# Down products of both layers of a conv-FFN by Strassen's seven products, summed in PSUM and by GpSimd and VectorE

### Which function is being tuned?

```python
def conv_ffn(h, w_up, conv_w, w_down):
    a = dwconv_centred(h @ w_up, conv_w)
    val, gate = jnp.split(a, 2, axis=-1)
    return (val * jax.nn.silu(gate)) @ w_down
...
        x = x + g2 * conv_ffn(hf, w_up[l], conv_w[l], w_down[l])
        if not last:
            hcf = modulate(rms_norm(xc, norm_ffn[l]), csh2, csc2)
            xc = xc + cg2 * conv_ffn(hcf, w_up[l], conv_w[l], w_down[l])
    return rms_norm(x, norm_final)
```

### What was edited?

The 1024 output features of the down product are four strips of 256, and the 2816 input features two halves of 11 tiles (DK). A strip with the tokens in two halves is a 2 by 2 block product, done with seven products of 11 matmuls (P1 to P7) in place of eight. GpSimd forms the weight sums S1 to S4, partly in place in the ring, and two of the sums of `hid` (X1, X3); VectorE forms X2 and X4. P6 is accumulated in PSUM on top of P1 after ScalarE has copied P1 out, and P7 on top of P6 after the next copy; VectorE adds copies and banks to `xT`. Layer 0 does all four strips so, layer 1 three, and its fourth by plain products. The ring holds two strips of 2816 KB in place of four of 1408 KB. The late weights come in 48 loads of 512 KB in place of 24 of 1024 KB, placed anew between the strips. The sums lie over tables that layer 1 needs, and GpSimd loads these again after layer 0's down product.

```diff
-            ring.stage(f"down{l}", 4, FT * 128, 2, [1] * 4)
+            ring.stage(f"down{l}", 2, FT * 256, 2, [2] * 2, at=1024)
+            ring.hold(0, 1024)
...
-            LATE_LOADS = (0, 0, 0, 0, 5, 9, 13, 16, 24)
+            LATE_LOADS = (0, 0, 18, 28, 48)
...
+                def w_dn(j, t):
+                    s, c = strip(f"down{l}", j, FT), (2 * t + j) * 256
+                    return [(s[:, k0:k0 + DK, :], wk["w_down_2"][l][:, k0:k0 + DK, c:c + 256]) for k0 in (0, DK)]
+                ring.fill(sp, f"down{l}", w_dn, late_loads if l == 0 else lambda n: None)
...
+        DN_ORDER = ("P5", "P1", "P2", "P4", "P6", "P3", "P7")
+        DN_LAST = ("P1", "P2", "P6", "P4", "P7", "P5", "P3")
...
-            for j in range(4):
-                ring.wait_loaded(pe, name, j, 0)
-                wj = strip(name, j, FT)
-                for k in range(FT):
...
-            for part, lo, hi in halves(l):
-                for j in range(4):
...
+        def dn_region(s, name, hw):
+            bank, part = {"P1": (0, 0), "P6": (0, 0), "P7": (0, 0), "P2": (1, 0), "P3": (1, 1), "P5": (2, 0), "P4": (2, 1)}[name]
+            if s == 3 and name in ("P3", "P5"):
+                bank = 3 - s % 2 * 4
+            return ps[:, s % 2 * 4 + bank, part * hw:part * hw + hw]
...
+            def product(s, which, left, right, between=lambda k: None):
+                for k in range(DK):
+                    between(k)
+                    mm = PE.matmul(dn_region(s, which, hw), left(k), right(k), start=k == 0 and which not in ("P6", "P7"),
+                                   stop=k == DK - 1, skip_group_check=which in ("P6", "P7"))
+                return mm
+            def seven(s):
+                j, t = s % 2, s // 2
+                a11, a12, a21, a22 = dn_parts(l, s)
+                first = lambda k: S1_dn[:, k, :] if k < 8 else S1_dn_rest[:, k - 8, :]
+                last = s == 3
+                done = 4 * l + s
+                ring.wait_loaded(pe, name, j, t)
+                if s == 0:
+                    pe.wait_ge(c_ready, FT * l + FT - 1)
+                elif s == 1:
+                    pe.wait_ge(c_ready, FT * (l + 1))
+                else:
+                    pe.wait_ge(x_added, x_part(l, "down", "_a", 2 * (s - 2)))
+                for idx, which in enumerate(DN_LAST if last else DN_ORDER):
+                    if (s, idx) in late_sums:
+                        late_sum_tensor(pe, late_sums[s, idx])
+                    if (s, idx) in late_turns:
+                        late_turn_tensor(pe, late_turns[s, idx])
+                    if which == "P5":
+                        pe.wait_ge(dn_s1, done + 1)
+                        pe.wait_ge(dn_t1, DK * (l + 1))
+                        mm = product(s, which, first, lambda k: X1_dn[:, k, 0:hw])
+                        mm.then_inc(dn_five, 1)
+                    elif which == "P1":
+                        if s == 0:
+                            pe.wait_ge(hid_ready, raised(FT * l + DK))
+                        product(s, which, lambda k: a11[:, k, :], lambda k: hid[:, k, a]).then_inc(dn_one, 1)
+                    elif which == "P2":
+                        product(s, which, lambda k: a12[:, k, :], lambda k: hid[:, DK + k, a],
+                                (lambda k: pe.wait_ge(hid_ready, raised(FT * l + DK + k + 1))) if s == 0 else lambda k: None).then_inc(dn_two, 1)
+                    elif which == "P4":
+                        pe.wait_ge(dn_t4, l + 1)
+                        mm = product(s, which, lambda k: a22[:, k, :], lambda k: X4_dn[:, k, 0:hw])
+                    elif which == "P6":
+                        pe.wait_ge(dn_one_kept, done + 1)
+                        pe.wait_ge(dn_s2, done + 1)
+                        pe.wait_ge(dn_t2, l + 1)
+                        product(s, which, (lambda k: a11[:, k, :]) if last else first, lambda k: X2_dn[:, k, 0:hw]).then_inc(dn_six, 1)
+                    elif which == "P7":
+                        pe.wait_ge(dn_six_kept, done + 1)
+                        pe.wait_ge(dn_s3, done + 1)
+                        pe.wait_ge(dn_t3, DK * (l + 1))
+                        mm = product(s, which, lambda k: a21[:, k, :], lambda k: dn_third(l)[:, k, :])
+                        if last:
+                            mm.then_inc(dn_half, 1)
+                    else:
+                        if last:
+                            pe.wait_ge(x_added, x_part(l, "down", "_a", 7))
+                            quarters_tensor(pe, "mix1_a", lambda k: hT[:, k, 0:CTX], CTX)
+                        pe.wait_ge(dn_s4, done + 1)
+                        mm = product(s, which, lambda k: a12[:, k, :], lambda k: hid[:, DK + k, b],
+                                     (lambda k: whole_tensor(pe, "mix1_a", CTX) if k == 5 else None) if last else lambda k: None)
                 strip_used(mm)
...
+            def plain(s):
+                ring.wait_loaded(pe, name, s % 2, s // 2)
+                wj = strip(name, s % 2, FT)
+                pe.wait_ge(x_added, x_part(l, "down", "_a", 2 * (s - 2)))
+                for part, lo, hi in halves(l):
+                    for m in range(2):
+                        for k in range(FT):
+                            if part == "_b" and m == 0 and k == 12:
+                                pe.wait_ge(x_added, x_part(l, "down", "_a", 7))
+                                quarters_tensor(pe, "final_a", lambda k: hT[:, k, 0:128], 128)
+                            if part == "_b" and m == 1 and k == 4:
+                                whole_tensor(pe, "final_a", hi - lo)
+                            mm = PE.matmul(ps[:, (4 if part == "_a" else 6) + m, 0:hi - lo], wj[:, k, m * 128:m * 128 + 128],
+                                           hid[:, k, lo:hi], start=k == 0, stop=k == FT - 1)
+                        if part == "_a" or m == 0:
+                            mm.then_inc(dn_half, 1)
+                strip_used(mm)
...
+            def one(s):
+                act.wait_ge(dn_one, 4 * l + s + 1)
+                if s == 0:
+                    act.wait_ge(hid_ready, raised(FT * (l + 1)))
+                elif s >= 2:
+                    act.wait_ge(x_added, x_part(l, "down", "_a", 2 * (s - 2)))
+                S.activation(dn_kept(s, "P1", hw), dn_region(s, "P1", hw), ACT.Copy).then_inc(dn_one_kept, 1)
+            def six(s):
+                act.wait_ge(dn_six, 4 * l + s + 1)
+                S.activation(dn_kept(s, "P6", hw), dn_region(s, "P6", hw), ACT.Copy).then_inc(dn_six_kept, 1)
...
+                if f == FT + 1:
+                    dve.wait_ge(dn_t1, DK * (l + 1))
+                    dve.wait_ge(hid_ready, raised(FT * l + FT - 1))
+                    V.tensor_tensor(X2_dn[:, 0:DK - 1, 0:hw], hid[:, DK:FT - 1, hw:n], X1_dn[:, 0:DK - 1, 0:hw], ALU.subtract)
                 if f >= 2:
                     hidden(f - 2)
+            dve.wait_ge(hid_ready, raised(FT * l + FT))
+            V.tensor_tensor(X2_dn[:, DK - 1, 0:hw], hid[:, FT - 1, hw:n], X1_dn[:, DK - 1, 0:hw], ALU.subtract).then_inc(dn_t2, 1)
+            dve.wait_ge(dn_t2, l + 1)
+            V.tensor_tensor(X4_dn[:, :, 0:hw], hid[:, DK:FT, 0:hw], X2_dn[:, :, 0:hw], ALU.subtract).then_inc(dn_t4, 1)
...
+        def down_vector(dve, st, l, late):
+            if l == 0:
+                late_pieces(dve, late, 0, 10)
+                dn_gather(dve, st, l, 0)
+                late_pieces(dve, late, 10, 16)
+                late_add(dve, 0)
+                late_pieces(dve, late, 16, 20)
+                dn_gather(dve, st, l, 1)
+                late_add(dve, 1)
+                late_pieces(dve, late, 20, 34)
+                late_add(dve, 2)
+                dn_gather(dve, st, l, 2)
+                late_pieces(dve, late, 34, 40)
+                late_add(dve, 3)
+                late_pieces(dve, late, 40, 48)
+            else:
+                for s in range(3):
+                    dn_gather(dve, st, l, s)
...
+        def dn_turned_pool(pool, l, f):
+            hw = (T - CTX * l) // 2
+            pool.wait_ge(hid_ready, raised(FT * l + f + 1))
+            if f < DK:
+                nc.gpsimd.tensor_tensor(X1_dn[:, f, 0:hw], hid[:, f, hw:2 * hw], hid[:, f, 0:hw], ALU.subtract).then_inc(dn_t1, 1)
+                return
+            k = f - DK
+            pool.wait_ge(dn_t1, DK * l + k + 1)
+            nc.gpsimd.tensor_tensor(dn_third(l)[:, k, :], hid[:, f, hw:2 * hw], hid[:, k, hw:2 * hw], ALU.subtract).then_inc(dn_t3, 1)
+        def dn_first_pool(pool, l, s):
+            a11, _, a21, a22 = dn_parts(l, s)
+            ring.wait_loaded(pool, f"down{l}", s % 2, s // 2)
+            if s:
+                pool.wait_ge(dn_six, 4 * l + s)
+                pool.wait_ge(dn_s4, 4 * l + s)
+            nc.gpsimd.tensor_tensor(S1_dn, a21[:, 0:8], a22[:, 0:8], ALU.add)
+            nc.gpsimd.tensor_tensor(S1_dn_rest, a21[:, 8:DK], a22[:, 8:DK], ALU.add).then_inc(dn_s1, 1)
```

(198 more changed lines are left out.)

74 lines of the change are left out of this document (35 added, 39 removed).

### Where does the old version spend its time?

How to read it: one execution, slowest core, us unless ns; L and a number is a source line. 1 busy time by engine, 2 the same in 40 slices (tenths; PEclk the granted TensorE clock), 3 DMA queues, 4 the chain that set the end, 5 groups by cost and what they waited for, 6 DMA issues and landing times.

```text
span 2443.3 us, 35466 instructions
## 1 busy us (share of the span) xinstructions
PE 2376.7 (97%) x14596; PEld 1923.0 (79%) x14596; DVE 1333.1 (55%) x2256; ACT 598.6 (25%) x1203; POOL 349.0 (14%) x250
## 2 busy tenths in 40 slices
PE   7999999999999899999999999999999998999999
PEld 3588888888885688668867778788884786999988
DVE  3176887887777142441273332466668336437951
ACT  3133333233322032342251001311120023112211
POOL 0012212122110100000102111022210000322310
PEclk9999999999999999999999999999999999999999
DMA  9433233323260525205301222233348541555662
GB/s 370 171 125 122 70 119 120 114 75 137 87 188 3 159 70 140 67 1 134 90 18 52 86 86 87 69 87 87 87 135 291 177 138 35 155 156 153 166 171 65
DMA packets 320818, 284.86 MB, mean 117 GB/s; under 512 B 27329, under 2 KB 300361, under 8 KB 320185
## 3 DMA queue, kind: packets, MB, share of 16 engines
q1 hardware_dynamic: 319002, 279.08, 37.2%
q0 software_dynamic: 1216, 3.93, 0.4%
q10 hardware_dynamic: 479, 0.13, 0.0%
HBM read 279.98 MB, written 3.15 MB: 116 GB/s over the span
## 4 chain that ended last, share of the span: by engine, by line
PE 86%; DVE 8%; DMA 2%; ACT 1%; issue 1%; SPq 1%; ACTq 0%; DVEq 0%
PE ps L806 14%; PE ps L1586 12%; PE ps L1499 8%; PE ps L1697 5%; PE ps L868 5%; PE ps L1682 4%; PE ps L1553 3%; PE ps L1532 3%; PE ps L921 3%; PE ps L1011 2%; PE ps L859 2%; PE ps L1029 2%; PE ps L1103 2%; DVE arena L2685 2%; PE ps L1324 2%; PE ps L1784 2%
## 5 line engine op out<-in xcount | busy, mean ns | idle before, releaser
L806 PE MATMUL ps<-hT,ring_mem 128*128 128x256 f32 x672 | 161.0, 382 | 0.0
L806 PE MATMUL ps<-xT,ring_mem 128*128 128x256 f32 x672 | 158.7, 379 | 0.0
L806 PEld LDWEIGHTS ps<-hT,ring_mem 128*128 128x128 f32 x672 | 125.4, 190 | 20.3 <-issue 3.3
L806 PEld LDWEIGHTS ps<-xT,ring_mem 128*128 128x128 f32 x672 | 127.7, 190 | 17.4
L1586 PE MATMUL ps<-hT,arena 128*128 128x256 f32 (+1 forms) x704 | 133.2, 334 | 6.9 <-ACT hT L565 6.9
L468 DVE RECIPROCAL rstd<-root 128x256 f32<-128x256 f32 (+2 forms) x17 | 28.2, 1659 | 199.3 <-ACT root L441 198.2
L1586 PE MATMUL ps<-arena 128*128 128x256 f32 (+1 forms) x704 | 130.5, 329 | 0.0
L1586 PEld LDWEIGHTS ps<-hT,arena 128*128 128x128 f32 x704 | 112.6, 196 | 17.2 <-issue 7.5
L1586 PE MATMUL ps<-hT,ring_mem 128*128 128x256 f32 (+1 forms) x704 | 123.0, 327 | 0.0
L1682 PE MATMUL ps<-arena,ring_mem 128*128 128x512 f32 (+1 forms) x352 | 116.9, 492 | 2.1 <-DVE arena L2695 2.0
L1697 PE MATMUL ps<-arena,ring_mem 128*128 128x256 f32 (+1 forms) x704 | 118.2, 328 | 0.0
(11 more groups left out here) (347 smaller groups left out, 4651.2 us busy)
## 6 DMA issues: line engine op xcount, KB each, us to landing
ring_mem<-in_w_up_dram SPq DMA_DIRECT2D x88, 512.0 KB, 5.1
ring_mem<-in_hg_w_in_dram SPq DMA_DIRECT2D x40, 1024.0 KB, 5.1
ring_mem<-in_w_in_dram SPq DMA_DIRECT2D x30, 1024.0 KB, 5.4
ring_mem<-in_w_mod_dram SPq DMA_DIRECT2D x12, 2048.0 KB, 7.6
arena<-in_w_mod_dram SPq DMA_DIRECT2D x24, 1024.0 KB, 5.5
ring_mem<-in_w_down_dram SPq DMA_DIRECT2D x16, 1408.0 KB, 7.2
ring_mem<-in_ada_w_dram SPq DMA_DIRECT2D x8, 2048.0 KB, 7.6
ring_mem<-in_mla_w_in_dram SPq DMA_DIRECT2D x9, 1024.0 KB, 5.3
```

What stands on the lines that cost most here:

```text
L806: mm = PE.matmul(dst, left[:, k, :], right[:, k, :], start=k == 0, stop=k == 3)
```

### How fast was the old version?

| | |
|---|---|
| median of 3 runs | 2448.04 us (2442.82 to 2448.75) |
| span of the profiled execution | 2443.3 us |
| PE busy | 2376.7 us (97%) |
| DVE busy | 1333.1 us (55%) |
| ACT busy | 598.6 us (25%) |
| POOL busy | 349.0 us (14%) |
| chain that ended last, by engine | PE 86%, DVE 8%, DMA 2% |
| chain, by line | L1682 (down, first four tiles) 4%, L1697 (down, last four tiles) 5% |

### What happened to the run time?

The kernel now needs 1.4% more time.

The kernel after took 2479.82 us (median of 4 runs, 2477.8 to 2481.78), the kernel before 2445.76 us beside it: a ratio of 1.0135, 95% interval 1.0122 to 1.0149. It is slower by 34 us.

What follows compares the result with a forecast made beforehand. TensorE was taken to bound the down products: 25 us saved, less 11 and 8 us at the starts, left some 6; gathers, about 1.5 us each, left 3, so 2445 us, range 2433 to 2458.

Steps and rivals of the forecast that it cites:

- Fewer matmuls: Down products on TensorE: 352 to 308 matmuls in layer 0 save 19.0 us; layer 1, 77 to 71.5 us, saves 6 us.
- unchanged cost a pass: TensorE's down products: cost follows the columns, 0.216 us a pass over 256, so Strassen's narrower matmuls lose nothing.
- The start: Before P5 of each down product: waiting for S1 adds 11 us idle in layer 0, 8 us net in layer 1.
- the remaining weight sums, 14 us a strip, fit under the 33 us and 17 us of its products: GpSimd's other weight sums in the down products, 14 us a strip, were to be hidden under TensorE's products.
- 64 of 1.28: VectorE's late pieces, counted as 64 of 1.28 us each.
- its strongest way to the slow side: GpSimd's sums and VectorE's late pieces slow each other, third strip late; two waits of 5 to 7 us give 2459 us.
- some 3: TensorE's idle time before layer 1's down product in the kernel before, some 3 us, making 11 us 8 net.
- the 1.5 us that was forecast: Last gathers ahead of the next norm and of the end, now two to three adds more: about 1.5 us each.
- all 25 us: Total saving on TensorE from both layers' down products, before the costs of start and gathers: 25 us.

### Why was the prediction wrong?

It said 2445 us, no change, with a range to 2458; the change made the kernel 34 us slower (2479.8 beside 2445.8 us, 1.0135).

**What was right.** Fewer matmuls were to save 19 us in layer 0 and 6 us in layer 1 at unchanged cost a pass (a matmul shows as two passes). The passes kept their 0.216 us over 256 columns, and TensorE was busy 151.4 us in layer 0's down product for 159.8 us before, although some of it ran at half clock. The start was to cost 11 us of idle time in each layer, because P5, the first of the seven products, waits for GpSimd's first weight sum S1: the trace has 11.9 and 12.3 us.

**The step that failed** is "the remaining weight sums, 14 us a strip, fit under the 33 us and 17 us of its products". They fit beside TensorE but not beside VectorE. In layer 0 VectorE sums layer 1's modulation rows during the down product, in 56 pieces of 1.28 us and 8 of 0.75 us (the prediction had counted 64 of 1.28), and TensorE's late row sums wait for them. Beside GpSimd's sums the 56 longer ones took 97.3 us for 70.6, the filters beside the first S1 and S3 7.8 us for 2.85, and two sums for layer 0's last products (X2, X4) came ahead of them on VectorE, 3.4 and 3.5 us. The pieces started 14.9 us later (1851.9 for 1837.0 us, 2.7 us of it the later start of the whole) and each took longer. TensorE then waited 7.1 us for the first row sum, 4.5 us for the third strip, whose load stood in the queue behind late weights that waited for VectorE, and 6.4 us for a row sum of the fourth strip: 18.0 us, where it had waited 0.7.

This is the main cause, and two runs show it. With VectorE's late pieces cut to 8 of their 1024 columns the kernel took 2453.7 us, 26 us less. With VectorE's work left whole and only GpSimd's sums of layer 0, all but the first S1, cut to 8 of 128 columns it took 2457.2 us, 22.7 us less, the pieces were back at 1.29 us, and of the 18.0 us of waits 1.7 were left. So it is not the length of VectorE's own list, with X2 and X4 in it, but GpSimd's sums beside it. The prediction had named this as its strongest way to the slow side, but at 5 to 7 us for each of two waits, 2459 us, and kept it out of the sum.

A smaller part is the order of the loads. With half of the third and fourth strip left unloaded the kernel took 2471.5 us, 8.4 us less: VectorE stood 10.8 us for late weights in place of 17.5. The strips of 2816 KB hold up the late weights queued behind them, and only four buffers of 512 KB cover that time. The two causes overlap, so their gains do not add up: with GpSimd's sums short the third strip landed at 1899.9 us for 1918.5, since VectorE freed the late buffers sooner.

**A wait of another kind** stands at the end of layer 0, 2.65 us before the last late row sum. It was there in every run of the changed kernel, also with the pieces and GpSimd's sums both short, so it is not GpSimd's doing. On VectorE a reciprocal and the eight multiplications of the next norm (2004.1 to 2008.6 us) stand ahead of the short add that TensorE waits for. The prediction had nothing for it, and no run moves it.

**A term that was missing**: what an idle TensorE loses afterwards. After each of the first four waits in layer 0 (11.9, 7.1, 4.5 and 6.4 us) the granted clock was 0.50, that is 1.2 GHz, and behind the first of them 22 passes took 7.2 us for 4.75. Read from the rows after these four waits that is about 2.3 to 2.7 us each, 9.8 us, and 1.8 us more in the input projection behind the fifth (16 passes in 5.41 us for 3.62). The sum for layer 0 nearly closes with it: 32.5 us of waits for 0.7, 9.8 us of clock, 19.0 us of matmuls saved make 22.6 us, and the trace has 23.4. The Trainium skill, "TensorE: Matmul & The Clock Gate", section "HAM oscillation — how this bites in real kernels", says that idle gaps of the engine drop its clock and that the next work starts slow; the 0.50 behind each wait agrees.

**The start** was right in size in layer 0, but its cause was only half told. With the first sums one place earlier in both layers the kernel took 2473.3 us, 6.5 us less, and no wait was left before P5 in layer 0; 3.8 and 2.8 us of wait for VectorE's last tiles and for X4 stood in its place. With the late pieces short as well it took 2448.2 us (1.0006, 0.9997 to 1.0016): even freed of late rows and with its first sum earlier, the change only reaches the kernel before, as layer 0's start keeps 7 us and layer 1's 10 us of waits. In layer 1 TensorE had idled 2.0 us at this place before, and not "some 3", so that the 12.3 us were 10.3 us more and not 8. Layer 1's end also went from 10.3 us (2433.0 to 2443.3) to 12.4 us (2466.9 to 2479.3) behind the last down matmul, near the 1.5 us that was forecast. So layer 1's down product and end, with 6 us of matmuls saved, came out 6.9 us longer. The shorter work of TensorE was real and was nowhere seen at the end. No run removes X2, X4 and the last gathers too, so it is not shown that all 25 us would come back then.

### What carries over to other kernels?

Before work goes to GpSimd, look at what VectorE does in the same stretch, not only at whether GpSimd has time: here 75 us of GpSimd sums stretched VectorE's list by some 40 us (26.7 for the 56 longer pieces, 5.6 for the 8 shorter, 5.0 for filters, 2.9 for adds), and the engine that looked half idle on average (55%) was the one that fed TensorE. A scheme with fewer matmuls pays at its start, where plain products can begin on the first tiles of the input and the sums need nearly all of them; price that start, and add the half clock behind each long wait, here 2.3 to 2.7 us a time.

### What did the runs show of the hardware?

- In these rows VectorE and GpSimd take turns for whole instructions. An add of two SBUF tiles that began beside a GpSimd sum ended just after it (3.37 us for 0.47), and a GpSimd sum that began beside a late piece took 0.86 us longer (4.02 us for 3.16), where 0.9 us of the piece was left. The Trainium skill, "SBUF — State Buffer", section "🔬 SBUF: two separate sides", calls this an exclusive lock that an instruction with two SBUF inputs takes for its whole length; the trace agrees.
- An instruction that reads one SBUF tile and a column of factors was caught too, in the timeline of after: a piece that took 0.75 us in the kernel before took 3.56 us beside a sum of GpSimd (line 3131).

```profile
1979.57 3.96 POOL L3131 TENSOR_TENSOR ring_mem<-ring_mem 128x1408 f32<-128x1408 f32 x1
...
1980.52 3.56 DVE L2876 TENSOR_SCALAR arena<-arena,sil_cols 128x1024 f32<-128x1024 f32 x1
1984.19 1.28 DVE L2874 SCALAR_TENSOR_TENSOR arena<-arena,sil_cols 128x1024 f32<-128x1024 f32 x1
```

- Behind the wait of 2.65 us at the end of layer 0, with the first sums earlier and pieces and sums short, 16 passes of 256 columns took 6.27 us for 3.62, at a granted clock of 0.50.
